# When each weight block of a streamed ring is written back as bfloat16

## The edit

`keep_until` returns 0 for every block. All 36 blocks are loaded as float32 and written back in supertile 0; supertiles 1 to 7 load all of them from the bfloat16 copy, by SyncE's queue. In number: 36 casting loads for 72, 252 bfloat16 loads for 216, and 36 write-backs as before, of which 36 instead of 9 fall into supertile 0. Every user of `keep_until` (`is_cast`, `landed`, `written`, `wait_slot`, `load_w`, `write_back`, `cast_w`) follows it; the places where SyncE and GpSimd come to a block stay where they are.

```diff
--- before.py
+++ after.py
@@ -42,7 +42,7 @@
 
 def keep_until(b):
 
-    return (0, 1, 2, 1)[b % 4]
+    return 0
 
 
 
```

## The computation

```python
xn = rmsnorm(h, norm_gain[l])
proj = jnp.einsum('bsd,dc->bsc', xn, w_in[l])                     # (B, S, 7168)
u_a, v_a, z_a, x_b, z_b, g_a, g_b = jnp.split(proj, SPLITS, axis=-1)
y_a = gmlp_spatial_gating(jax.nn.gelu(u_a), jax.nn.gelu(v_a), ...)   # 128x128 causal mixing per head
y_a = jnp.einsum('bsc,cd->bsd', y_a * jax.nn.silu(z_a), w_a_down[l])
y_b = s5_scan(x_b, ...)                                           # 32 groups, complex state 64
glu_p, glu_q = jnp.split(jnp.einsum('bsc,ce->bse', jax.nn.gelu(y_b), w_glu[l]), 2, axis=-1)
y_b = glu_p * jax.nn.sigmoid(glu_q)
y_b = jnp.einsum('bsc,cd->bsd', y_b * jax.nn.silu(z_b), w_b_down[l])
merged = jax.nn.sigmoid(g_a) * y_a + jax.nn.sigmoid(g_b) * y_b
h = h + jnp.einsum('bsd,de->bse', merged, w_out[l])
return rmsnorm(h, final_gain)
```

## Baseline

| | before |
|---|---|
| time, median of 3 runs | 2297.13 us (2291.5 to 2612.3) |
| profiled execution: time, span of the slowest core | 2297.41 us, 2295.9 us |
| spans of the 8 cores | 2264.1 to 2295.9 us |
| TensorE busy | 2119.3 us, 92% |
| VectorE, ScalarE, GpSimd busy | 1193.1, 826.2, 829.6 us |
| chain that ended last | PE 75%, DVE 11%, DMA 5%, issue 4% |
| DMA moved | 343.11 MB, mean 149 GB/s |
| q1 (issued to hardware queues) | 269.45 MB, 38.6% of 16 engines |
| q0 (issued by GpSimd, software) | 71.31 MB, 14.4% of 16 engines |
| ring<-wf, float32 loads | 72, 9.0 us from issue to landing |
| ring<-wsc, bfloat16 loads | 216, 4.5 us |
| wsc<-ring, write-backs | 36, 8.1 us |

### Its profile

One profiled execution on the slowest core, in us unless ns is written; L12 is line 12 of the kernel. 1 busy time (PEld: TensorE's weight loads), 2 busy tenths in 40 slices (PEclk: granted clock), 3 DMA queues, 4 the chain that ended last, 5 costly groups with the idle time before them and its releaser, 6 DMA issues.

```text
span 2295.9 us, 36707 instructions; the slowest of 8 cores (2264.1 to 2295.9 us)
## 1 busy us (share of the span) xinstructions
PE 2119.3 (92%) x11152; PEld 985.5 (43%) x11152; DVE 1193.1 (52%) x1833; ACT 826.2 (36%) x1251; POOL 829.6 (36%) x1122
## 2 busy tenths in 40 slices
PE   0797769899799999999999999999999999999995
PEld 0343334344344444444444444444444444444442
DVE  6758215394155933667245932668145842558132
ACT  2252212443125432354225532354225532353223
POOL 3558022580116701463016701364016801264015
PEclk9998889999899999999999999999999999999997
DMA  6744577865876549462556337362555427352421
GB/s 150 147 92 91 84 137 199 222 153 121 153 214 220 156 93 238 150 212 89 139 201 202 129 77 227 118 221 98 134 187 195 151 79 225 111 184 74 138 92 74
DMA packets 172236, 343.11 MB, mean 149 GB/s; under 512 B 89104, under 2 KB 89104, under 8 KB 172048
## 3 DMA queue, kind: packets, MB, share of 16 engines
q1 hardware_dynamic: 152464, 269.45, 38.6%
q0 software_dynamic: 19584, 71.31, 14.4%
HBM read 308.98 MB, written 69.48 MB: 165 GB/s over the span
## 4 chain that ended last, share of the span: by engine, by line
PE 75%; DVE 11%; DMA 5%; issue 4%; POOL 3%; ACT 1%; DVEq 0%; SPq 0%; POOLq 0%; ACTq 0%
PE psA L425 58%; PE psA L436 13%; DVE s L1013 1%; POOL s L1156 1%; DMA gyd<-ub 1%; DVE s L995 1%; PE psA L537 1%; DVE bn L1023 1%; DMA U<-gyd 1%; DMA y<-s 1%; PE psA L477 1%; DVE s L989 1%; DMA U<-ubd 1%; DVE s L990 1%; PE psA L470 1%
## 5 line engine op out<-in xcount | busy, mean ns | idle before, releaser
L425 PE MATMUL psA<-xnT,ring 128*128 128x512 bf16 x5056 | 1169.8, 381 | 2.9 <-ACT vn L695 2.9
L425 PEld LDWEIGHTS psA<-xnT,ring 128*128 128x128 bf16 x5056 | 482.6, 98 | 561.9 <-issue 14.1
L1081 DVE SCALAR_TENSOR_TENSOR vn<-th,psA 128x512 bf16<-128x512 bf16 x128 | 87.9, 687 | 444.5 <-PE psA L425 444.0
L436 PE MATMUL psA<-ring,xnT 128*128 128x512 bf16 x1024 | 230.0, 384 | 11.9 <-ACT vn L695 9.1
L1320 POOL TENSOR_TENSOR szb<-tq,szb 128x512 bf16<-128x512 bf16 x64 | 73.7, 1152 | 462.5 <-DVE tq L1092 462.5
L425 PE MATMUL psA<-gusz,ring 128*128 128x512 bf16 x1024 | 240.8, 379 | 0.0
L436 PE MATMUL psA<-ring,vn 128*128 128x512 bf16 x1024 | 222.3, 379 | 0.0
L1023 DVE BATCH_NORM_STATS2 bn<-psA 128x6 f32<-128x512 f32 x128 | 82.5, 686 | 185.7 <-ACT psA L700 184.6
L1102 DVE SCALAR_TENSOR_TENSOR tq<-th,psA 128x512 bf16<-128x512 bf16 x128 | 87.9, 687 | 174.9 <-PE psA L425 167.2
L740 ACT ACTIVATE th<-psA 128x512 bf16<-128x512 f32 x128 | 76.5, 597 | 264.8 <-PE psA L425 264.8
L769 ACT ACTIVATE th<-psA 128x512 bf16<-128x512 f32 x128 | 76.4, 597 | 248.5 <-PE psA L425 248.5
(11 more groups left out here) (147 smaller groups left out, 2370.2 us busy)
## 6 DMA issues: line engine op xcount, KB each, us to landing
ring<-wsc SPq DMA_DIRECT2D x216, 512.0 KB, 4.5
xin<-x SPq DMA_DIRECT2D x88, 512.0 KB, 7.2
ring<-wf POOLq DMA_DIRECT2D x72, 512.0 KB, 9.0
y<-s POOLq DMA_DIRECT2D x64, 512.0 KB, 4.3
wsc<-ring SPq DMA_DIRECT2D x36, 512.0 KB, 8.1
gusz<-x SPq DMA_DIRECT2D x32, 512.0 KB, 7.2
ub<-xT SPq DMA_DIRECT2D x23, 512.0 KB, 8.0
U<-xT SPq DMA_DIRECT2D x16, 512.0 KB, 9.6
```

Of the source, the lines that this page charges most:

```text
L425: i = e.matmul(bank(bk), lhsT=ring[slot][:, step * k + o:step * k + o + 128], rhs=rhs(k), start=(k == 0), stop=(k == nk - 1))
L436: i = e.matmul(bank(2 * pr + hf), lhsT=src[:, k, 128 * C:128 * C + 128], rhs=ring[slot][:, o:o + 512], start=(k == 0), stop=(k == 7))
L1081: e.scalar_tensor_tensor(out=yag[:, ct, 512 * h:512 * h + 512], in0=th[:, i % 4, :], scalar=1.0, in1=bank((6, 7, 2, 3)[i % 4]), op0=ALU.ad ...
```

## Measured

Run time went down by 0.8%.

The changed kernel took 2276.38 us (median of 5 runs, 2267.68 to 2278.85) beside 2291.9 us for the kernel before. These medians differ by 15.5 us. The ratio of the undisturbed runs is 0.992, 95% interval 0.989 to 0.9949, which is 18 us gained, with 12 to 25 us inside the interval. The profiled execution took 2270.54 us, its slowest core had a span of 2269.0 us, and its cores lay between 2250.4 and 2269.0 us.

A forecast was written before the change was run, and what follows sets the result against it. The prediction took the kernel to be bound by TensorE matmuls and summed 2297 - 20 (second supertile) + 5 (first supertile) = 2282 us, range 2266 to 2302, with 0.92 for within 2%.

The forecast's parts named there:

- TensorE sets the time, and only the second supertile has something to give: Window 640 to 920 us: TensorE busy 279.18 of 280, nothing to win; window 360 to 640 us: busy only 254.00 us.
- The ceiling of 28 us, of which 20 were expected back: Second supertile: 146 missing matmuls worth 28 us, lower granted clock included; 20 us of it expected back.
- Both kinds of traffic were blamed: Second supertile: the small round trips share DMA engines and SyncE queue with 27 float32 loads and 18 write-backs.
- GpSimd's part was called off the path: GpSimd: the issue slots of the float32 loads are off the path; no size given.
- The charge of 5 us for the first supertile: First supertile: 27 more write-backs of 512 KB cost 5 us through slower DMAs and later x rows.
- VectorE's tables alone: First supertile: TensorE is starved by the table chain of VectorE, not by weights; no size given.
- The slow way that had been named: First supertile grows 25 us or more as write-backs hold the queue, second's round trips still wait: about 2315 us.

## Looking back

### Why the prediction was right, and where its reasons were not

**The main cause.** The kernel was faster by 18 us (2276.38 us, ratio 0.992, against 2282 us and 0.9934 forecast) because nine of the removed float32 loads no longer meet the two small round trips of the second supertile (the second 1024 of a core's tokens), for which TensorE waited. In a round trip four pieces of 256 KB each are written to device memory by SyncE's queue and read back transposed: ubd stands ahead of the state space part, gyd behind it. With only these nine loads (blocks 5, 6, 7, 25, 26, 27, 29, 30, 31 of the second supertile) float32 again, the kernel took 1.002 of the time before; with the other 27 float32 again and these nine bfloat16, it took 0.9932. The meeting can be read from the two queues on the slowest core of before (start, duration of the issue, queue, line, what):

```profile
419.37 1.35 SPq L213 DMA_DIRECT2D ubd<-ub  x2
...
420.59 1.60 POOL L1126 DMA_DIRECT2D ring<-wf  x3
424.00 0.33 SPq L217 DMA_DIRECT2D U<-ubd  x1
```

GpSimd comes to blocks 5, 6 and 7 behind its output stores, and issues the three loads in a burst. 2 us later SyncE issues the read of ubd, whose 256 KB then take 16.43 us. Around the last gyd read, which is issued at 601.33 us and takes 17.80 us, GpSimd issues a float32 load at 592.87, 601.44 and 605.59 us. Both reads stand in the chain of waits of the same core (start, us, what):

```profile
424.00 16.43 DMA U<-ubd
...
589.96 11.31 DMA gyd<-ub
601.33 17.80 DMA U<-gyd
```

While the ubd read was under way, from 424 to 440 us, the packets of GpSimd's queue (q0, the three loads and output stores) took 79.3% of the 16 engines' time, and those of SyncE's queue (q1) 25.1%:

```profile
q1 hardware_dynamic: 1485, 1.06, 25.1%
q0 software_dynamic: 713, 2.58, 79.3%
```

In the changed kernel no piece of a round trip stands in the chain of the second supertile, on any core. The same two reads there, the first of ubd (issued at 429.15 us) and the last of gyd (at 587.50 us), KB and us from issue to landing:

```profile
U<-ubd SPq DMA_DIRECT2D x1, 256.0 KB, 4.6
U<-gyd SPq DMA_DIRECT2D x1, 256.0 KB, 3.5
```

It is single reads that were stretched: the median of the four ubd reads between 360 and 640 us only went from 5.9 to 5.1 us, that of the four gyd reads from 10.3 to 4.2 us. Before the change the first ubd read took 14.9 to 16.4 us on all eight cores, and TensorE waited 3.9 to 7.3 us for it. For the gyd read it waited long (6.6 to 14.3 us) only on cores 0, 2, 5 and 7, which were the four latest, and at most 0.9 us on the others.

**TensorE sets the time, and only the second supertile has something to give: right.** The window 360 to 640 us went from 254.00 to 279.43 us busy and from a granted clock of 0.95 to 1.00. The next one stayed full (279.18 and 278.94 us). With the other 27 float32 loads put back, nine of them in the third supertile, that window was still 279.17 us busy.

**The ceiling of 28 us, of which 20 were expected back: right in place, a little low.** On the slowest core 1317 matmuls became 1464, which is nearly all of the 28 us; by the chain, 30.9 us were won between 331 and 867 us. In the time of the kernel, the float32 loads are worth 0.97% or 22 us, from 1.0023 with them put back to 0.9926 without. The loads had to be priced as the whole of the idle time and the lower granted clock with it, since no other wait took its place.

**Both kinds of traffic were blamed, 27 float32 loads and 18 write-backs of the second supertile as sharers of the DMA engines and of SyncE's queue: the step that failed.** The float32 loads are not in SyncE's queue but in GpSimd's, and it is they that cost. With 27 writes of the same size put in the places of the removed write-backs, the kernel took 0.9921, no more than the 0.9926 without them. The DMA share was the misleading number. It was 0.71 with the added writes and no wait above 1.0 us, 0.70 before the change with waits of 14.3 and 7.3 us, and 0.58 on the slowest core of the kernel with nine float32 loads, which waited 15.3 and 5.9 us. In these runs the DMA share of a window said little; what was issued just ahead of the transfer that TensorE waited for said it.

**GpSimd's part was called off the path: only half right.** Its issuing time cost nothing that shows: with 27 float32 loads issued by GpSimd away from the round trips the kernel took 0.9932, beside 0.9926 with none. Near the round trips it is another matter. With the 36 loads of the bfloat16 copy issued by GpSimd at the old places, the kernel took 0.9955, about 7 us more than with SyncE as the issuer (two intervals that overlap slightly) and about 16 us less than with float32 sources. Whether the float32 bytes or the cast make up these 16 us was not tried. A reason that fits is the order within a queue. The added writes went out by SyncE behind a step of a round trip, in the same queue, and did no harm; GpSimd's loads come by another queue and run beside the round trip whenever they are issued. By the Trainium skill, "DMA: Bandwidth & Descriptors", section "SWDGE vs HWDGE vs iDMA", the two kinds of issue feed different internal queues of each DMA engine, and the engine takes turns between them. The trace agrees as far as it goes: from 424 to 440 us packets of both queues were under way (79.3% and 25.1%). No run here observed the turns themselves, so that they are what stretched the read is argued and not shown. That a DMA with a cast has to be issued by GpSimd is stated by the same page and section; it is why the float32 loads couldn't simply be moved to SyncE's queue.

**Why float32 loads weigh more than their half megabyte.** The profile gives the time that the packets of each queue took, as a share of 16 engines, over the whole span. Before and after:

```profile
q1 hardware_dynamic: 152464, 269.45, 38.6%
q0 software_dynamic: 19584, 71.31, 14.4%
```

```profile
q1 hardware_dynamic: 157648, 288.33, 42.4%
q0 software_dynamic: 14400, 52.44, 9.5%
```

36 float32 loads fewer take 14.4% of 2295.9 us less 9.5% of 2269.0 us, 115 us or 3.2 us each; 36 bfloat16 loads more take 42.4% of 2269.0 less 38.6% of 2295.9, 76 us or 2.1 us each. Three float32 loads are thus worth 9.6 us of all 16 engines, not far from the 11.8 us by which the first ubd read was longer (16.43 against 4.6 us). That float32 loads near the round trips are the cause is shown by the nine loads; that the amount follows this arithmetic is only a match.

**The charge of 5 us for the first supertile: right in size, which is partly luck.** With the write-backs early and the float32 loads as before, the kernel was 5.3 us (1.6 to 8.9) slower than before. But the charge was made for slower DMAs and later x rows. The x rows and krd were not late: krd went out at 251.00 against 251.33 us, and the four x loads that were out by 156.9 us before were out by 156.6 us. On the slowest core 4.6 us arose in the last gyd round trip, whose read took 11.04 instead of 4.24 us. That is the largest of the cases: over the four late cores of each trace this read landed at 326.4 to 329.7 us before and at 329.8 to 331.0 us after, 2.2 us later in the mean. Which transfer lengthened it, and where the rest of the 5.3 us lies, was not tried.

Nor is TensorE held in the first supertile by VectorE's tables alone, as had been said: on the slowest core it waited 49.1 us in one piece for VectorE, but also 18.2 us for gyd reads up to 400 us, and 24.4 us after the change. This round trip still meets float32 loads (two are issued at 302.46 and 305.92 us while its last write, of 301.28 us, is under way), which neither the prediction nor an experiment took up.

The slow way that had been named, write-backs that hold the queue until the first supertile is 25 us longer, did not occur (its price of 2315 us was also off from its own terms, as 2297 + 25 is 2322): the queue waited 40.8 us more for landings, but waited 16.0 us less for the krd table and 29.0 us less for squares.

### What to carry to other kernels

Look for the small transfers that the bounding engine waits for, and keep loads that another engine's queue issues away from them; here a quarter of the loads carried the whole cost, and bytes moved elsewhere cost nothing that showed. Do not take a DMA share for a measure of contention: 0.71 went with no long wait and 0.58 with 15.3 us. Test a guess of contention by putting back the suspected transfers in two sets, near the wait and far from it, before all of them are changed.

### What was not expected of the hardware

The second supertile moved 207 GB/s at a DMA share of 0.71 on its core with TensorE busy 278.65 of 280 us, while 170 GB/s at 0.70 with a few casting loads at the wrong moment cost 26 us of it. And a core of each pair was late. In the profiled execution after, cores 0, 2, 4 and 6 had spans of 2250.4 to 2255.9 us, and their last write of gyd in the first supertile took 4.0 to 6.1 us; cores 1, 3, 5 and 7 had 2265.1 to 2269.0 us, and theirs took 13.8 to 18.6 us. Before the change the late ones were cores 0, 2, 5 and 7, with 2288.6 to 2295.9 us against 2264.1 to 2267.8 us, and theirs took 19.2 to 22.7 us against 4.4 to 13.2 us. Which core of a pair is late changes from run to run. The time of the kernel is set by the late ones; what makes them late was not tried.
